# Two blocks of input projection ahead of the first norm in a 512-token block pair

## The diff under test

The first norm (r = 0) becomes "wide": ScalarE writes g*x, not normalized, into `X0H`, VectorE the remainder into `X0L`, blocks 0 and 1 multiply those, and the first four output tiles are multiplied by 1/rms (`by_rms`) before the token shift. The sum of squares is spread over all partitions by one matmul of the summed squares with `ones`, placed behind block 0. `operand(0)` still makes `XH`/`XL`, for the blocks from 2 on, now from a reciprocal of 128x512. The lower parts of weight blocks 0 to 2 go to VectorE. The loads are issued as parameters, constants, first half of x, weight block 0, second half of x, weight blocks 1 to 3.

```diff
-POOL_LOW = (0, 1, 2, B0["out"], B0["out"] + 1, B0["out"] + 2)
+POOL_LOW = (B0["out"], B0["out"] + 1, B0["out"] + 2)
 SUMMED = (2, 4)
+WIDE = (0, 2, 4)
...
+        X0H = at("X0H", [KT, S], ar + 40 * KB, F32R)
+        X0L = [at(f"X0L{i}", [4, S], ar + 16 * KB * i, F32R) for i in range(2)]
...
+            sp.dma_start(par[:, :], params).then_inc(in_par, 16)
+            sp.dma_start(cst[:, 0:first], consts[:, 0:first]).then_inc(in_par, 16)
             sp.dma_start(XT[:, 0:4, :], xT[:, 0:4, :]).then_inc(in_x, 16)
+            sp.dma_start(raw[:, 0, :], wstream[0]).then_inc(loaded[0], 16)
             sp.dma_start(XT[:, 4:8, :], xT[:, 4:8, :]).then_inc(in_xb, 16)
-            sp.dma_start(cst[:, 0:first], consts[:, 0:first]).then_inc(in_par, 16)
-            sp.dma_start(par[:, :], params).then_inc(in_par, 16)
-            for n in range(RING):
+            for n in range(1, RING):
                 sp.dma_start(raw[:, n, :], wstream[n]).then_inc(loaded[n], 16)
...
(TensorE, raw_blocks)
-                        if b == 0:
+                        if b == 0 and r in SUMMED:
                             pe.wait_ge(sq_ready, KT * r + k + 1)
                             mm(mb[:, 0, :], ones, sq[:, k % 2, :], start=(k == 0),
                                stop=(k == KT - 1)).then_inc(sq_used, 1)
+                        elif b == 0 and k == KT - 1:
+                            pe.wait_ge(sq_used, KT * (r + 1))
+                            mm(mb[:, 0, :], ones, sqa[:, :], start=True, stop=True).then_inc(st_sum, 1)
...
-            norm(0)
-            stage_blocks("in", 11, (xn_ready, 1))
+            raw_blocks("in", 0)
+            stage_blocks("in", 9, (xn_ready, 1), start=2)
...
(ScalarE)
+            act.wait_ge(in_par, 32)
             act.wait_ge(in_x, 16)
             for k in range(KT):
                 if k == 4:
                     act.wait_ge(in_xb, 16)
+                raw_upper(0, k, "ln_attn_pre")
                 square(k, XT[:, k, :])
-            act.wait_ge(in_par, 32)
-            split_hi(0, 16)
+                if k in (1, 5, 7):
+                    split_hi({1: 0, 5: 1, 7: 2}[k], 16)
+            ahead(B0["in"])
             norm_root(0)
+            take_s(0, 0)
+            take_s(1, 1)
             for k in range(KT):
                 operand_upper(0, k)
-                if k in (1, 4):
-                    split_hi(1 + k // 3, 16)
...
(VectorE)
             for k in range(KT):
-                add_squares(k)
+                raw_low(0, k, "ln_attn_pre")
+                if k:
+                    add_squares(k - 1)
+                if k in (1, 5, 7):
+                    lows({1: 0, 5: 1, 7: 2}[k])
+            add_squares(KT - 1)
             norm_recip(0)
-            dve.wait_ge(in_par, 32)
+            lows(3)
             operand(0, "ln_attn_pre")
...
                 e = ev[:, t % 4, :]
+                if t < 4:
+                    link(by_rms(e[:, 2:S + 2]))
```

More of the change, by code:

```diff
@@ L52, in parts_to @@
     return n + 1 if n < MOE else MOE + 2 * (n - MOE + 1)
-POOL_LOW = (0, 1, 2, B0["out"], B0["out"] + 1, B0["out"] + 2)
+POOL_LOW = (B0["out"], B0["out"] + 1, B0["out"] + 2)
 OPERANDS = {0: 0, 2: 8, 4: 16, 6: 24, 7: 32}
 SUMMED = (2, 4)
+WIDE = (0, 2, 4)
 OTHERS = {r: sum(x not in SUMMED for x in range(r + 1)) for r in range(9)}
-RAW = {2: 0, 4: KT, 7: 2 * KT}
+NARROW = {r: sum(x not in WIDE for x in range(r + 1)) for r in range(9)}
+RAW = {0: 0, 2: KT, 4: 2 * KT, 7: 3 * KT}
 PCOLS = [("ln_attn_pre", 8), ("mu", 14), ("w_decay0", 4), ("w_iclr0", 4), ("k_k", 4), ("k_a", 4), ("r_k", 4),
@@ L302, in in_beats, with raw_of @@
                             side["head_" + name](ct)
+        def raw_of(r, k):
+            return (X0H[:, k, :], X0L[k // 4][:, k % 4, :]) if r == 0 else (XRH[:, k, :], XRL[:, k, :])
         def g_bank(k, banks):
@@ L494, in norm_spread @@
             def norm_spread(r, nt=TT):
-                pe.wait_ge(rs_ready, OTHERS[r])
+                pe.wait_ge(rs_ready, NARROW[r])
                 for t in range(nt):
@@ L515, in raw_blocks @@
                             last = mm3(acc[:, (t + j) % 4, :], (wh[:, n % RING, k, j, :], wl[:, n % RING, k, j, :]),
-                                       (XRH[:, k, :], XRL[:, k, :]), k == 0, k == KT - 1)
+                                       raw_of(r, k), k == 0, k == KT - 1)
                             if k == KT - 1:
                                 last.then_inc(acc_ready, 1)
-                        if b == 0:
+                        if b == 0 and r in SUMMED:
                             pe.wait_ge(sq_ready, KT * r + k + 1)
@@ L1176, in norm_root @@
                     actv(sml[:, 60:61], cs("eps", 0, 1), ACT.Sqrt)
-                if r in SUMMED:
-                    act.wait_ge(sq_used, KT * (r + 1))
+                if r in WIDE:
+                    if r in SUMMED:
+                        act.wait_ge(sq_used, KT * (r + 1))
+                    else:
+                        act.wait_ge(st_sum, OTHERS[r])
                     actv(sqa[:, :], mb[:, 0, :], ACT.Sqrt, bias=cs("eps", 0, 1), scale=1.0 / D).then_inc(sd_ready, 1)
@@ L1188, in operand_upper, with raw_upper @@
                 actv(XH[:, k, :], tmp[:, k % 2, :], ACT.Copy).then_inc(s["op_hi"], 1)
+            def raw_upper(r, m, gname):
+                actv(raw_of(r, m)[0], XT[:, m, :], ACT.Copy, scale=pr(gname, m)).then_inc(s["rx_hi"], 1)
+            act.wait_ge(in_par, 32)
             act.wait_ge(in_x, 16)
@@ L1194, in _ @@
                     act.wait_ge(in_xb, 16)
+                raw_upper(0, k, "ln_attn_pre")
                 square(k, XT[:, k, :])
-            act.wait_ge(in_par, 32)
-            split_hi(0, 16)
+                if k in (1, 5, 7):
+                    split_hi({1: 0, 5: 1, 7: 2}[k], 16)
+            ahead(B0["in"])
             norm_root(0)
+            take_s(0, 0)
+            take_s(1, 1)
             for k in range(KT):
                 operand_upper(0, k)
-                if k in (1, 4):
-                    split_hi(1 + k // 3, 16)
             for b in range(13):
-                if b < 10:
+                if 0 < b < 10:
                     ahead(B0["in"] + b)
@@ L1214, in _ @@
                     if t < 14:
-                        take_s(t, t)
+                        if b:
+                            take_s(t, t)
                     elif t < 18:
@@ L1353, in _ @@
             norm_root(1)
-            def raw_upper(r, m, gname):
-                actv(XRH[:, m, :], XT[:, m, :], ACT.Copy, scale=pr(gname, m)).then_inc(s["rx_hi"], 1)
             for m in range(KT):
@@ L1606, in _ @@
                     if q == 0:
-                        act.wait_ge(rs_ready, OTHERS[7])
+                        act.wait_ge(rs_ready, NARROW[7])
                     act.wait_ge(s["f_tok"], q + 1)
@@ L1692, in operand @@
                 dve.wait_ge(rb_ready, r + 1)
-                rms = sqa[:, :] if r in SUMMED else mb[:, 1, :]
+                rms = sqa[:, :] if r in WIDE else mb[:, 1, :]
                 if r:
@@ L1721, in raw_low @@
                 dve.wait_ge(s["rx_hi"], RAW[r] + k + 1)
-                v.scalar_tensor_tensor(out=XRL[:, k, :], in0=XT[:, k, :], scalar=pr(gname, k),
-                                       in1=XRH[:, k, :].bitcast(F32), op0=ALU.mult,
+                v.scalar_tensor_tensor(out=raw_of(r, k)[1], in0=XT[:, k, :], scalar=pr(gname, k),
+                                       in1=raw_of(r, k)[0].bitcast(F32), op0=ALU.mult,
                                        op1=ALU.subtract).then_inc(s["rx_lo"], 1)
@@ L1751, in low @@
                                 ALU.subtract).then_inc(split_done, 1)
-            lowered = [3]
+            lowered = [0]
             def lows(n):
@@ L2361, in route @@
                 dve.wait_ge(s["rt_lg"], 2)
-                dve.wait_ge(rs_ready, OTHERS[7])
+                dve.wait_ge(rs_ready, NARROW[7])
                 link(v.tensor_tensor(lg[:, :, :], acc[:, :, 0:20], rs.unsqueeze(2).to_broadcast([P, TT, 20]), ALU.mult))
```

## What the kernel has to compute

```python
def rms_norm(x, g, eps=1e-6):
    return x * lax.rsqrt(jnp.mean(x * x, axis=-1, keepdims=True) + eps) * g

p = rms_norm(x, ln_attn_pre) @ w_in           # [512, 1024] @ [1024, 3328]
p, q, k, v = split(p)                         # 1792 columns, then 3 x 512
xs = p + (token_shift(p) - p) * mu            # token_shift: the token before, 0 first
...                                           # rwkv mix, attention, FFN; second block
```

## The kernel as it stood

| what | value |
|---|---|
| time, median of 3 runs | 1805.04 us |
| the profiled execution: time, span | 1805.03 us, 1803.2 us |
| TensorE busy in the span | 1565.3 us (87%) |
| VectorE, ScalarE, GpSimd busy | 1094.1, 707.5, 65.4 us |
| 0 to 20 us: TensorE busy, DMA share | 3.92 us, 0.92 |
| 20 to 40 us: TensorE busy, granted clock | 13.70 us, 0.92 |
| 40 to 60 us: TensorE busy, granted clock | 20.00 us, 1.00 |
| 60 to 80 us: TensorE busy, matmuls | 20.00 us, 90 |

### Its profile

The page is one execution under the profiler, slowest core; times in us unless marked ns, Lnnn a source line. Parts: engine busy times, 40 slices in busy tenths (PEclk is TensorE's granted clock), DMA queues, the critical chain, the costliest instruction groups (busy, mean ns, idle before and its releaser), DMA issues.

```text
span 1803.2 us, 26133 instructions
## 1 busy us (share of the span) xinstructions
PE 1565.3 (87%) x10716; PEld 1303.8 (72%) x10716; DVE 1094.1 (61%) x1640; ACT 707.5 (39%) x1044; POOL 65.4 (4%) x42
## 2 busy tenths in 40 slices
PE   5998678787868999999998989999998979778992
PEld 3887556575656788888876778788788848678882
DVE  6421565464555883673767999544864454577774
ACT  4222333332324432332344422223444344357773
POOL 3000000000030000000000000000000000110003
PEclk9998898786978999999998999999999999789996
DMA  5334000000032223222231222223235202479985
GB/s 215 107 99 182 1 2 2 1 3 24 9 133 70 72 101 108 94 93 94 94 119 58 81 94 94 93 81 119 94 110 171 70 24 71 156 242 350 333 330 199
DMA packets 42820, 198.08 MB, mean 110 GB/s; under 512 B 4176, under 2 KB 4304, under 8 KB 29392
## 3 DMA queue, kind: packets, MB, share of 16 engines
q1 hardware_dynamic: 34896, 175.47, 27.5%
q0 software_dynamic: 3584, 12.58, 2.1%
q10 hardware_dynamic: 4224, 8.39, 1.2%
HBM read 175.46 MB, written 20.97 MB: 109 GB/s over the span
## 4 chain that ended last, share of the span: by engine, by line
PE 66%; DVE 18%; ACT 6%; DMA 6%; issue 3%; POOL 1%; SPq 0%; DVEq 0%; POOLq 0%; ACTq 0%
PE acc L446 17%; PE acc L448 17%; PE acc L447 17%; DMA raw<-wstream 5%; DVE CA L2132 2%; PE acc L682 2%; DVE wl L1749 2%; DVE XL L1705 1%; PE mb L682 1%; DVE wl L1735 1%; ACT wh L1137 1%; PE acc L922 1%; PE mb L521 1%; POOL YG L436 1%; PE mb L587 1%
## 5 line engine op out<-in xcount | busy, mean ns | idle before, releaser
L446 PE MATMUL acc<-XH,wh 128*128 128x512 f32 x1104 | 442.0, 400 | 42.4 <-DVE XL L1688 14.8
L447 PE MATMUL acc<-XL,wh 128*128 128x512 f32 x1104 | 435.9, 395 | 0.0
L448 PE MATMUL acc<-XH,wl 128*128 128x512 f32 x1104 | 435.7, 395 | 0.0
L1137 ACT ACTIVATE wh<-raw 128x2048 fp32r<-128x2048 f32 x99 | 189.4, 1915 | 286.6 <-DMA raw<-wstream 286.6
L446 PEld LDWEIGHTS acc<-XH,wh 128*128 128x128 f32 x1104 | 211.3, 191 | 92.8 <-issue 25.9
L447 PEld LDWEIGHTS acc<-XL,wh 128*128 128x128 f32 x1104 | 211.5, 192 | 45.9 <-issue 2.2
L448 PEld LDWEIGHTS acc<-XH,wl 128*128 128x128 f32 x1104 | 210.9, 191 | 44.9
L1749 DVE TENSOR_TENSOR wl<-raw,wh 128x2048 fp32r<-128x2048 f32 x93 | 212.0, 2286 | 50.5 <-ACT wh L1137 47.7
L1158 ACT ACTIVATE ev<-acc 128x512 f32<-128x512 f32 x146 | 86.0, 597 | 226.2 <-PE acc L448 217.5
L1735 DVE TENSOR_TENSOR wl<-raw,wh 128x1024 fp32r<-128x1024 f32 x96 | 116.9, 1222 | 43.1 <-ACT wh L1124 41.9
L1124 ACT ACTIVATE wh<-raw 128x1024 fp32r<-128x1024 f32 x96 | 101.4, 1061 | 34.9 <-DMA raw<-wstream 34.3
(11 more groups left out here) (506 smaller groups left out, 2645.4 us busy)
## 6 DMA issues: line engine op xcount, KB each, us to landing
raw<-wstream SPq DMA_DIRECT2D x99, 1024.0 KB, 4.8
raw<-wstream SPq DMA_DIRECT2D x96, 512.0 KB, 6.0
YD<-cst SPq DMA_DIRECT2D x8, 1024.0 KB, 11.0
YD<-YB ACTq DMA_DIRECT2D x8, 1024.0 KB, 12.2
XT<-xT SPq DMA_DIRECT2D x2, 1024.0 KB, 6.2
XT<-xT SPq DMA_DIRECT2D x1, 2048.0 KB, 8.2
XD<-HN SPq DMA_DIRECT2D x4, 512.0 KB, 2.6
out<-XTK SPq DMA_DIRECT2D x4, 512.0 KB, 2.7
```

Source lines behind the costliest of these rows:

```text
L446: mm(out_, a[0], b[0], start=start, stop=False)
L447: mm(out_, a[0], b[1], start=False, stop=False)
L448: return mm(out_, a[1], b[0], start=False, stop=stop)
L1137: actv(wh[:, n % RING].rearrange("p a b c -> p (a b c)"), raw[:, n % RING, :], ACT.Copy).then_inc(hi_done, 1)
```

## Timing with the edit

The kernel needs nearly the same time, 0.40% less.

The changed kernel took 1798.33 us (median of 20 runs, 1791.01 to 1802.14), the kernel before 1804.03 us (median of 20, 1797.17 to 1810.85). The ratio is 0.9960 with a 95% interval of 0.9948 to 0.9972: faster by 5.7 us by the medians, by 5 to 9.4 us by the interval. The prediction was 1796.3 us with a range of 1789.5 to 1803.

A forecast was written before the change was run, and what follows sets the result against it. The prediction took TensorE to run without a gap from 36 us on, so the gain is the earlier end of the first blocks: 52.3 less about 43.7, 8.6 us. This gave 1796.3 us, range 1789.5 to 1803.

The forecast's parts named there:

- the end of the first two blocks: End of blocks 0 and 1 on TensorE: from 52.3 to about 43.7 us, a gain of 8.6 us.
- a drop of the clock in TensorE's wait: TensorE's wait ahead of block 1: if the clock drops there, block 1 ends at 44.5 us, the last of 43 to 44.5.
- all that block 0 lost before down to its feed: Block 0 before: 20.6 us for 10.8 us of matmuls, the rest lost by the feed.
- VectorE would set the pace: First blocks after TensorE's start: VectorE's list of about 19 us and some 3 us of waits end near 31.
- block 2 would be fed in time: Block 2: first operand near 41, later slices each 1.45 us against 1.35 consumed, so no stall.
- weight block 0 lands a 1 MB transfer earlier, near 10: Loads at the kernel's start: weight block 0 lands near 10 instead of 12.66 us.
- TensorE starts near 14.5: Start of block 0: TensorE starts near 14.5 us, after an upper part (1.91) and VectorE's lower part (2.28).
- VectorE's hold under GpSimd: Block 0 before: VectorE's subtraction took 4.60 us while GpSimd's ran for 4.53, the most visible feed loss.
- faster by over half a per cent: Whole kernel: faster by over 0.5%, given a chance of 0.49.
- within half a per cent: Whole kernel: time within 0.5% of before, given a chance of 0.47.

## Looking back

### Why the prediction was right, and where a step was off

The main cause of the gain: before, TensorE began the second block 21 us after the first (20.98 and 42.03), for about 11 us of matmuls. Each slice came from VectorE behind the norm, and VectorE was held twice, by 3.9 us each, while GpSimd subtracted: TensorE stood still for 1.35 and 3.97 us and then ran about ten matmuls at half its pace (granted clock 0.57), 1.7 us more. The change takes away both the start behind the norm and the holds. Most of the gain comes with either alone. The measure is the start of the eviction of block 7, ScalarE's copy of that block's sums, from which on all kernels do the same work. With GpSimd's three subtractions given to VectorE and the norm still first, it came 7.6 us earlier than before and the kernel took 1797.99 us against 1805.50. With the projection ahead of the norm and the subtractions still on GpSimd it came 7.0 us earlier, and the kernel took 1799.71: VectorE was held twice there too, but TensorE had slices in hand and stopped for 0.68 us only. With both, in the change as made, it came 8.5 us earlier. So the two parts replace each other; they do not add up.

- The prediction took the time from the end of the first two blocks: 52.3 before, 43 to 44.5 after, a gain of 8.6 us. The first matmul of block 2 started at 52.92 before and at 44.38 after, 8.54 us earlier, and so did the eviction of block 7. This term was right, but that it agrees to a tenth is luck: both ends lie 0.6 to 0.7 us later than it took them. The first was read from the start of an eviction, which comes when one of the block's two tiles is done. For the second, 44.5 was to come from a drop of the clock in TensorE's wait; the clock held (matmuls each 0.23 us behind it), and block 1 began at 33.08 instead of 32.
- It put all that block 0 lost before down to its feed. The two stops were 5.3 us; some 4 us more were TensorE's slow pace, about 2.3 at its start, where the changed kernel had 1.6, and 1.7 behind the second stop.
- It said that VectorE would set the pace and its additions of squares end near 31; they ended at 32.46, TensorE waiting 2.66 us for them. Right in kind, 1.5 us late: VectorE's list of remainders, additions and lower parts began at 11.41, not near 9 as 31 less the 22 us of the list has it, and took 21.05 us.
- It said that block 2 would be fed in time (first operand near 41, then one each 1.45 us). The first was ready at 41.95, the next each 1.39 us, and TensorE had no gap. Right.
- The step that missed is the start: "weight block 0 lands a 1 MB transfer earlier, near 10" and so "TensorE starts near 14.5". It started at 17.18. The block landed near 11.6 (issued at 2.14, 9.5 us to landing). ScalarE's split of that block started at 12.86, against 12.66 before, because ScalarE was still busy with x ahead of it: the first half of x, now behind the parameters, ended ScalarE's wait at 9.28 instead of 5.99, and the load of its function table (1.28 us), which ran at 0.76 before, ran only then. From there the chain is two slices of x on ScalarE, the split (1.89), VectorE's lower part (2.29, from 14.78) and the first matmul. With the old order of loads put back into the changed kernel TensorE started at 16.95 and the eviction of block 7 came 0.2 us earlier, so the new order was worth nothing, where the prediction had 2.6 us. The miss cost the forecast little: TensorE had to wait for VectorE's list anyway. But ScalarE's late start is also what VectorE's list began behind.
- What the prediction did not see is that most of the gain could be had by giving GpSimd's subtractions to VectorE alone. It named VectorE's hold under GpSimd as the most visible loss but priced only the whole change.
- The measured gain is 5.7 us by the medians and 5 to 9.4 by the interval of the ratio, which contains the predicted 8.6 (1805.04 less 8.6 is 1796.4; the prediction wrote 1796.3). It gave faster by over half a per cent 0.49 and within half a per cent 0.47; measured was 0.4%, the second. In the four other kernels the whole time fell by 5.8 to 8.7 us against the kernel before, where the eviction of block 7 came 7.0 to 9.2 us earlier. The profiled executions differ by 5.4 us in span although the first blocks differ by 8.5. The stretches that are the same in all kernels show why this difference is not evidence of a loss:

| profiled execution | block 7's eviction to the last ahead of the experts | from there to the end |
|---|---|---|
| before | 1416.6 us | 268.9 us |
| changed | 1415.3 us | 273.3 us |
| norm first, lower parts by VectorE | 1412.8 us | 270.1 us |
| projection first, lower parts by GpSimd | 1414.9 us | 271.8 us |
| changed, old order of loads | 1412.4 us | 268.6 us |
| changed, sum inside block 1 | 1419.2 us | 271.2 us |

(Starts of evictions taken from the traces, the end from the span.) They scatter by 7 and 5 us without any order that follows the edits. The changed kernel's own tail was the longest, 4.5 us over that of before; the kernel that differs from it by nothing but the first five loads had the shortest. Whether a small part of the gain is lost there in every execution, these runs don't tell.

### What to carry to other kernels

Before a second engine is given elementwise work to relieve a busy one, look in the timeline whether the two exclude each other; here two of three 4.5 us subtractions on GpSimd held VectorE for 7.8 us on the critical path, and the same work on VectorE, in its idle time and behind its urgent loop, put the start off by 0.6 us. When a change does two things that shorten the same stretch, price each alone: the smaller edit, GpSimd's subtractions given to VectorE, brought 7.6 of 8.5 us. Measure such a change at a fixed point soon behind it, as whole runs of one kernel here spread over 8 to 17 us.

### What the runs showed of the hardware that was not expected

- A transfer issued ahead does not help an engine whose program meets other waits first: in the changed kernel the table load of ScalarE stood behind the wait for x and ran at 9.28, where it ran at 0.76 before. Each took 1.28 us. Weight block 0, landed near 11.6, was taken up at 12.86. The Trainium skill, page "ScalarE: Activation LUTs", section "What ACT_TABLE_LOAD costs", has about 1283 ns for the load itself; the trace agrees. The drain of about 1380 ns that it adds for a switch to another set does not show here: ScalarE's split ended at 31.34, the next load ran from 31.35 for 1.28 us, and the ACTIVATE behind it started at 32.65.
- With the same start from idle (17.18 and 17.30 us) TensorE kept the pace of 0.43 us from matmul to matmul (512 columns, so 1.2 GHz) until 20.6 in the changed kernel and until 23.4 in the same kernel with the sum matmul moved into block 1, then went to 0.23 us. Up to there the two run the same instructions, and the profile gives a granted clock of 1.00 for both stretches; it made 1.3 us at the end of block 0. In the kernel before the slow pace came back behind a wait of 3.97 us (granted clock 0.57 from 36.2 to 40.2 us); in the changed one it did not behind a wait of 2.66 us.
- In the kernel with the projection first and GpSimd subtracting, VectorE's reciprocal of 128x512 (one input in SBUF) ran from 37.81 for its usual 3.35 us while GpSimd was still busy until 38.58 (from 33.97, 4.61 us), so the two overlap for 0.8 us; the instructions with two inputs in SBUF were held to 4.49 and 4.60 us.
